# Up projection of a gated MLP in split precision: one 512-column matmul for the high weight half, and another order of weight buffers and down units

### What does this kernel compute?

```python
D_MODEL = 2048
SEQ = 256
D_FF = 5632

def conv_ffn(h, w_up, conv_w, conv_b, w_down):
    # gated MLP with centred depthwise conv (3 taps) over positions; h: [B,S,D]
    u = h @ w_up                     # [256,2048] @ [2048,11264]
    u = depthwise_conv3(u, conv_w) + conv_b
    gate, value = split(u, 2)        # 5632 channels each
    return (silu(gate) * value) @ w_down
```

### What was edited?

In the up projection, the high weight half is kept stationary for one matmul over 512 columns, the high and the low half of h side by side, into a whole bank; the low weight half takes another matmul of 256 columns into the first half of that bank. The two halves of the bank are summed at the eviction by a copy on ScalarE and an addition on VectorE. A slab now takes four banks instead of two, and the banks of the down projection are shared with it. The low half of a unit is written over its raw buffer, which is free only after TensorE's use; there are five raw and three high buffers. The down projection takes its units by pairs of column groups. Hardware loops of the MLP are written out.

```diff
-RAW = 4
-SPLIT = 2
+RAW = 5
+SPLIT = 3
...
-            by_column_group(w["w_down"][layer], done, part, (512,) * 4)
+            for pair in range(2):
+                for k in range(0, part, 4):
+                    for cg in range(2):
+                        units.append(rows(w["w_down"][layer], done + k, 4, (2 * pair + cg) * 512, 512))
...
-    c.raw = [sb(f"raw{i}", [P, UNIT]) for i in range(RAW)]
+    for i in range(RAW):
+        c.raw.append(sb(f"raw{i}", [P, UNIT]))
+        c.low.append(nc.alloc_sbuf_tensor_at(f"low{i}", [P, UNIT], F32R, offset=nc.sbuf_base - 4 * UNIT))
-    c.hh = sb("h_high", [P, KT, S], F32R)
-    c.hl = sb("h_low", [P, KT, S], F32R)
+    c.h = sb("h", [P, KT, 2, S], F32R)
+    c.hh, c.hl = c.h[:, :, 0, :], c.h[:, :, 1, :]
...
 def load_unit(c, sp, u):
     if u >= RAW:
-        sp.wait_ge(c.w_low, u - RAW + 1 + i * per)
+        sp.wait_ge(c.w_used, u - RAW + 1)
...
 # ffn, ScalarE
+                if j == 0:
+                    act.wait_ge(c.w_used, u0 + 4 * (n0 + 1))
+                    act.activation(cv[:, n0 % 2, :, :], c.psum[:, up_banks(n0), S:2 * S], ACT.Copy).then_inc(copied, 1)
...
 # ffn, VectorE (the convolution then reads v instead of the banks)
+                if j == 0:
+                    dve.wait_ge(copied, s0 + n0 + 1)
+                    dve.tensor_tensor(v[:, par, :, :], c.psum[:, up_banks(n0), 0:S], cv[:, par, :, :], ALU.add).then_inc(summed, 1)
...
 # ffn, TensorE, up
-                pe.wait_ge(conv, s0 + n0 + 1 + i)
+                if s0 + n0 >= 2:
+                    pe.wait_ge(summed, s0 + n0 - 1)
+                if g0 and n0 < 2:
+                    pe.wait_ge(taken, 2 * (g0 - 2 + 2 * n0))
...
-                            ins = three(pe, out, wh[:, k, m * P:(m + 1) * P], wl[:, k, m * P:(m + 1) * P],
-                                        c.hh[:, kt, :], c.hl[:, kt, :],
-                                        kt == 0 and m == 0, kt == 15 and m == 1, skip=True)
+                            pe.matmul(bank[:, :], wh[:, k, m * P:(m + 1) * P], c.h[:, kt, :, :].rearrange("p a n -> p (a n)"),
+                                      start=kt == 0, stop=False, skip_group_check=True)
+                            ins = pe.matmul(bank[:, 0:S], wl[:, k, m * P:(m + 1) * P], c.hh[:, kt, :],
+                                            start=False, stop=kt == 15, skip_group_check=True)
...
 # ffn, TensorE, down
-                for g in range(4):
-                    if g0 + g >= 2:
-                        pe.wait_ge(taken, 2 * (g0 + g - 1))
+                for pair in range(2):
+                    pe.wait_ge(summed, s0 + slabs - 1 + pair)
                     for q in range(per):
-                        u = u0 + 4 * slabs + g * per + q
-                        pe.wait_ge(c.w_low, u + 1)
-                        if g == 0:
-                            pe.wait_ge(lowered, s0 + 2 * (q + 1))
+                        for g in (2 * pair, 2 * pair + 1):
+                            u = u0 + 4 * slabs + pair * 2 * per + 2 * q + g % 2
+                            pe.wait_ge(c.w_low, u + 1)
+                            if g == 0:
+                                pe.wait_ge(lowered, s0 + 2 * (q + 1))
```

More of the change, by code:

```diff
@@ L115, in sb @@
         return ctx.enter_context(nc.sbuf_tensor(name, shape, dt))
-    c.bank = [ctx.enter_context(nc.psum_tensor(f"bank{i}", [P, 512], F32)) for i in range(8)]
-    c.raw = [sb(f"raw{i}", [P, UNIT]) for i in range(RAW)]
+    c.psum = ctx.enter_context(nc.psum_tensor("bank", [P, 8, 512], F32))
+    c.bank = [c.psum[:, i, :] for i in range(8)]
+    c.raw, c.low = [], []
+    for i in range(RAW):
+        c.raw.append(sb(f"raw{i}", [P, UNIT]))
+        c.low.append(nc.alloc_sbuf_tensor_at(f"low{i}", [P, UNIT], F32R, offset=nc.sbuf_base - 4 * UNIT))
     c.high = [sb(f"high{i}", [P, UNIT], F32R) for i in range(SPLIT)]
-    c.low = [sb(f"low{i}", [P, UNIT], F32R) for i in range(SPLIT)]
     c.x = sb("x", [P, TB, D])
-    c.hh = sb("h_high", [P, KT, S], F32R)
-    c.hl = sb("h_low", [P, KT, S], F32R)
+    c.h = sb("h", [P, KT, 2, S], F32R)
+    c.hh, c.hl = c.h[:, :, 0, :], c.h[:, :, 1, :]
     c.spare = nc.alloc_sbuf_tensor_at("spare", [P, 2 * KT * S], F32, offset=nc.sbuf_base - 8 * KT * S)
@@ L146, in make_core, with load_unit, split_high, split_low @@
     return c
[L152 to L156, removed]
+def load_unit(c, sp, u):
+    if u >= len(c.units):
+        return
+    src = c.units[u]
     k, n = src.shape[1], src.shape[2]
     if u >= RAW:
-        sp.wait_ge(c.w_low, u - RAW + 1 + i * per)
+        sp.wait_ge(c.w_used, u - RAW + 1)
     dst = c.raw[u % RAW][:, 0:k * n].rearrange("p (k n) -> p k n", k=k)
     sp.dma_start(dst, src).then_inc(c.arrived[u % RAW], 16)
-def split_high(c, act, u, i=0, per=0):
+def split_high(c, act, u):
     if u >= len(c.units):
         return
-    act.wait_ge(c.arrived[u % RAW], 16 * (u // RAW + 1) + i * (per // RAW * 16))
+    act.wait_ge(c.arrived[u % RAW], 16 * (u // RAW + 1))
     if u >= SPLIT:
-        act.wait_ge(c.w_used, u - SPLIT + 1 + i * per)
+        act.wait_ge(c.w_used, u - SPLIT + 1)
     n = c.units[u].shape[1] * c.units[u].shape[2]
     act.activation(c.high[u % SPLIT][:, 0:n], c.raw[u % RAW][:, 0:n], ACT.Copy).then_inc(c.w_high, 1)
-def split_low(c, dve, u, i=0, per=0):
+def split_low(c, dve, u):
     if u >= len(c.units):
         return
-    dve.wait_ge(c.w_high, u + 1 + i * per)
+    dve.wait_ge(c.w_high, u + 1)
     n = c.units[u].shape[1] * c.units[u].shape[2]
-    dve.tensor_tensor(c.low[u % SPLIT][:, 0:n], c.raw[u % RAW][:, 0:n],
+    dve.tensor_tensor(c.low[u % RAW][:, 0:n], c.raw[u % RAW][:, 0:n],
                       c.high[u % SPLIT][:, 0:n].bitcast(F32), ALU.subtract).then_inc(c.w_low, 1)
@@ L184, in split_view @@
     k, n = c.units[u].shape[1], c.units[u].shape[2]
-    return [t[u % SPLIT][:, 0:k * n].rearrange("p (k n) -> p k n", k=k) for t in (c.high, c.low)]
+    return [t[:, 0:k * n].rearrange("p (k n) -> p k n", k=k) for t in (c.high[u % SPLIT], c.low[u % RAW])]
 def load_steps(c, sp, n):
@@ L629, in ffn @@
     with st:
+        v = sb("v", [P, 2, 4, S])
         cv = sb("cv", [P, 2, 4, S])
         sg = sb("sg", [P, 2, 2, S])
-        centred, conv, silu, gated, rounded, lowered, own, taken = (sem(x) for x in (
-            "centred", "conv", "silu", "gated", "rounded", "lowered", "own", "taken"))
+        copied, summed, centred, conv, silu, gated, rounded, lowered, own, taken = (sem(x) for x in (
+            "copied", "summed", "centred", "conv", "silu", "gated", "rounded", "lowered", "own", "taken"))
         block = st.enter_context(c.nc.Block())
@@ L642, in ffn, with final_unit, up_banks, down_bank @@
         taps = c.conv[layer]
-        def columns(n, half, k, s0):
-            return c.w["w_up"][layer][k * P:(k + 8) * P, bass.ds((n + s0) * 256 + half * FF, 256)]\
-                .rearrange("(k p) n -> p k n", p=P)
+        def final_unit(slabs, g):
+            return (g // 2) * slabs + slabs - 2 + g % 2
+        def up_banks(n0):
+            return slice(0, 4) if n0 % 2 else slice(4, 8)
+        def down_bank(g, t):
+            return c.bank[(4, 0)[g // 2] + 2 * (g % 2) + t]
         @block.sync
@@ L653, in _ @@
             for u0, s0, slabs, _ in parts:
[L655 to L660, removed]
+                for j in range(6 * slabs):
                     load_unit(c, sp, u0 + j + RAW)
@@ L664, in _, with centre @@
         def _(act):
-            def centre(n0, s0, i=0):
+            def centre(n0, s0):
                 par = n0 % 2
@@ L669, in centre, with after @@
                     ch = (q // 2) * FFC + 2 * (s0 + n0) + q % 2
[L670 to L677, removed]
+                    act.activation(cv[:, par, q, :], v[:, par, q, :], ACT.Identity, bias=taps[:, 3, ch:ch + 1],
+                                   scale=taps[:, 1, ch:ch + 1]).then_inc(centred, 1)
+            def after(j, u0, s0, n0):
+                if j == 0:
+                    act.wait_ge(c.w_used, u0 + 4 * (n0 + 1))
+                    act.activation(cv[:, n0 % 2, :, :], c.psum[:, up_banks(n0), S:2 * S], ACT.Copy).then_inc(copied, 1)
+                elif j == 1:
+                    act.wait_ge(summed, s0 + n0 + 1)
+                    centre(n0, s0)
                 elif j == 2:
-                    act.wait_ge(conv, s0 + n0 + 3 + i)
+                    act.wait_ge(conv, s0 + n0 + 1)
                     g = cv[:, n0 % 2, 0:2, :]
@@ L682, in after @@
                 elif j == 3:
-                    act.wait_ge(gated, s0 + n0 + 1 + i)
-                    act.activation(c.yh[:, bass.ds(i * 2 + 2 * n0, 2), :], sg[:, n0 % 2, :, :], ACT.Copy).then_inc(rounded, 1)
+                    act.wait_ge(gated, s0 + n0 + 1)
+                    act.activation(c.yh[:, 2 * n0:2 * n0 + 2, :], sg[:, n0 % 2, :, :], ACT.Copy).then_inc(rounded, 1)
             split_high(c, act, parts[0][0] + 1)
@@ L689, in _ @@
                     split_high(c, act, u0 + j + AHEAD)
[L690 to L694, removed]
```

(92 more changed lines are left out.)

### What does the profiler show before the change?

One profiled execution on the slowest core, in us unless ns is written; L12 is line 12 of the kernel. 1 busy time (PEld: TensorE's weight loads), 2 busy tenths in 40 slices (PEclk: granted clock), 3 DMA queues, 4 the chain that ended last, 5 costly groups with the idle time before them and its releaser, 6 DMA issues. The chain is left out here.

```text
span 3769.8 us, 51011 instructions
## 1 busy us (share of the span) xinstructions
PE 3487.3 (93%) x21319; PEld 3166.1 (84%) x21319; DVE 1914.3 (51%) x2401; ACT 1554.6 (41%) x1746; POOL 0.2 (0%) x4
## 2 busy tenths in 40 slices
PE   7998999999999999998999999979789897799987
PEld 6778999989979979887998999968679776688866
DVE  5665554555544444445554554554544445444444
ACT  4444543444444333344543443443333334433433
POOL 0000000000000000000000000000000000000000
PEclk9999999999999999999999999989879998898998
DMA  5434566566554546444555555535416344353433
GB/s 197 153 113 157 178 201 201 179 204 198 182 178 149 185 145 196 153 143 155 181 186 190 181 188 188 182 134 190 155 59 189 134 135 160 111 177 115 150 103 134
DMA packets 444972, 613.30 MB, mean 163 GB/s; under 512 B 11634, under 2 KB 323000, under 8 KB 443377
## 3 DMA queue, kind: packets, MB, share of 16 engines
q1 hardware_dynamic: 441328, 604.35, 48.8%
q10 hardware_dynamic: 3456, 6.29, 0.5%
HBM read 608.45 MB, written 8.44 MB: 164 GB/s over the span
## 5 line engine op out<-in xcount | busy, mean ns | idle before, releaser
L179 DVE TENSOR_TENSOR low<-raw,high 128x2048 fp32r<-128x2048 f32 (+6 forms) x560 | 1243.7, 2221 | 1514.7 <-ACT high L171 1514.6
L171 ACT ACTIVATE high<-raw 128x2048 fp32r<-128x2048 f32 (+6 forms) x560 | 1040.6, 1858 | 1796.3 <-PE bank L198 1769.7
L196 PE MATMUL bank<-h_high,high 128*128 128x256 f32 x3584 | 1016.8, 284 | 14.5 <-DVEq L743 6.8
L197 PE MATMUL bank<-h_low,high 128*128 128x256 f32 x3584 | 1016.2, 284 | 0.0
L198 PE MATMUL bank<-h_high,low 128*128 128x256 f32 x3584 | 1016.2, 284 | 0.0
L196 PEld LDWEIGHTS bank<-h_high,high 128*128 128x128 f32 x3584 | 690.1, 193 | 16.5 <-issue 9.1
L197 PEld LDWEIGHTS bank<-h_low,high 128*128 128x128 f32 x3584 | 690.1, 193 | 0.2
L198 PEld LDWEIGHTS bank<-h_high,low 128*128 128x128 f32 x3584 | 690.1, 193 | 0.0
L196 PE MATMUL bank<-high,h_high 128*128 128x512 f32 (+7 forms) x1600 | 559.1, 349 | 24.4 <-PEq L379 11.8
L198 PE MATMUL bank<-high,h_low 128*128 128x512 f32 (+7 forms) x1600 | 556.0, 347 | 0.0
L197 PE MATMUL bank<-low,h_high 128*128 128x512 f32 (+7 forms) x1600 | 554.8, 347 | 0.0
(11 more groups left out here) (235 smaller groups left out, 1847.8 us busy)
## 6 DMA issues: line engine op xcount, KB each, us to landing
raw<-in_w_up SPq DMA_DIRECT2D x176, 1024.0 KB, 5.0
raw<-in_w_down SPq DMA_DIRECT2D x88, 1024.0 KB, 5.0
raw<-in_b_w_qkv SPq DMA_DIRECT2D x72, 1024.0 KB, 5.0
raw<-in_w_in SPq DMA_DIRECT2D x32, 1024.0 KB, 5.0
raw<-in_w_out SPq DMA_DIRECT2D x32, 1024.0 KB, 5.1
raw<-in_w_in SPq DMA_DIRECT2D x32, 820.0 KB, 4.5
raw<-in_a_w_qkv SPq DMA_DIRECT2D x24, 1024.0 KB, 5.2
raw<-in_b_w_o SPq DMA_DIRECT2D x24, 1024.0 KB, 5.0
```

What stands on the lines that cost most here:

```text
L171: act.activation(c.high[u % SPLIT][:, 0:n], c.raw[u % RAW][:, 0:n], ACT.Copy).then_inc(c.w_high, 1)
L179: dve.tensor_tensor(c.low[u % SPLIT][:, 0:n], c.raw[u % RAW][:, 0:n], c.high[u % SPLIT][:, 0:n].bitcast(F32), ALU.subtract).then_inc(c.w_l ...
L196: pe.matmul(out, lh, rh, start=start, stop=False, skip_group_check=skip)
L197: pe.matmul(out, lh, rl, start=False, stop=False, skip_group_check=skip)
```

### How fast was the old version?

| | |
|---|---|
| median of 3 runs | 3773.38 us (3770.24 to 3773.93) |
| the profiled execution | 3771.66 us, its span 3769.8 us |
| TensorE busy | 3487.3 us, 93% of the span, 21319 matmuls |
| VectorE busy | 1914.3 us, 51% |
| ScalarE busy | 1554.6 us, 41% |
| mean granted TensorE clock | 0.959 |
| matmuls h_high x high (line 196) | 3584, of which the up projection has 16 in each of its 176 units |
| TensorE busy between 880 and 1000 us (inside the first MLP) | 120.00 of 120.00 us, granted clock 1.00 |
| VectorE and ScalarE busy in the same stretch | 65.70 and 51.66 us |
| DMA share and rate in the same stretch | 0.57, 184 GB/s |

### What did the forecast say?

TensorE was taken to bound the MLP, through the distances between matmul starts. From 3773.4 us, minus 36, 10 and 2, came 3725 us, and 3723 us with a little from the third high buffer; range 3702 to 3742 us.

### Faster or slower?

Faster: a run takes 1.5% less time than it did.

| | before | after |
|---|---|---|
| median | 3771.81 us (4 runs, 3767.43 to 3773.93) | 3712.98 us (4 runs, 3707.10 to 3720.59) |
| ratio to before | | 0.9847, 95% interval 0.9825 to 0.9868 |
| profiled span | 3769.8 us | 3713.3 us |
| TensorE busy, matmuls | 3487.3 us, 21319 | 3453.4 us, 18503 |
| VectorE, ScalarE busy | 1914.3, 1554.6 us | 1968.9, 1587.2 us |

What follows compares the result with a forecast made beforehand.

Steps and rivals of the forecast that it cites:

- TensorE sets the pace in the MLP, and the price is the distance between starts: MLP: TensorE is busy throughout at full clock, VectorE and ScalarE about half, so time is the sum of matmul start distances.
- the added eviction work: Up projection's eviction: one more operation per slab of 22 us, on engines half idle, adds nothing to the kernel's time.
- A k step from 0.359 to 0.346 us, 36 us in all: Up projection: each k step gets 13 ns shorter with the 512-column matmul; over 2816 steps 36 us less.
- The two waits for y_low, 10 us: MLP down projection: paired units delay the first use of the last slab's y_low, so two 5.1 us waits go, 10 us.
- 2 us for the semaphore at the entries of the MLPs: Start of each MLP: of the 6.8 us of waits for the semaphore, 2 us are saved.
- The third high buffer counts as nothing, with 2 us for a little gain in other projections: Weight splits: one unit more slack counts as nothing; a little gain in other projections takes 3725 to 3723 us.
- The way to a slower kernel: Outside up and down projections: weights run one unit less ahead; 0.2 us at each of 296 units, 59 us; slower 0.03.

### Why the prediction held, and which of its terms did not

The forecast was 3723 us, with a range of 3702 to 3742 us; the kernel took 3713 us, 3772 before. The main cause, and the largest of three, is the one that was forecast: in the up projection the high weight half multiplies both halves of h in one matmul of 512 columns instead of two of 256. With that alone put back, as two matmuls of 256 columns with everything else as changed, the kernel took 3738.2 us, 25 us more, and the up stretches of the first MLP had their old lengths to 0.01 us. The other two causes were put back in the same way: the old order of the down units cost 12.5 us, two high buffers for three 21 us. The terms of the forecast's sum were off in both directions, and their errors cancelled in part, which is luck: 9 us too much for the matmuls, too little for the waits, and nothing for the third high buffer in the first mixer, which became 10.2 us shorter.

**TensorE sets the pace in the MLP, and the price is the distance between starts.** Right. It was busy throughout each up stretch before and after, and the added eviction work cost nothing: with the eviction as changed but the matmuls as before, VectorE was busy for 114 us instead of 104 in an up stretch, which took 184.31 us in both.

**A k step from 0.359 to 0.346 us, 36 us in all.** (One k step is the product of one 128 x 128 weight block; it was three matmuls and is two.) The mechanism was right, the size was not: 26.9 us, of which the spacing makes 25.6. The forecast took the distances of pure streams, 0.2267 us for 512 columns and 0.1197 us for 256, and added them. In the mixed stream that held in part 1 of each MLP (346.7 ns a pair) and failed in parts 2 and 3 (353.3 ns), which make up 1792 of the 2816 steps: only half of the 13 ns was gained there. What decided it was the way in: parts 2 and 3 follow the down matmuls without a gap. With a pause of 0.3 us added before them the pairs went to 346.7 ns, the up stretches became 9.9 us shorter, and the kernel took 3705.0 us, 8 us less than the change itself, though single executions of the two overlap. What inside the engine keeps the two spacings apart is open.

**The two waits for y_low, 10 us.** Right that the paired order removes them: with the order alone put back both waits of 5.1 us returned. Too small in size: with the order put back the down projection of the third part, which has these waits, was 14.6 us longer over both MLPs in the trace, and the medians were 12.5 us apart. (From before to after it became 17 us shorter; 2.4 us of that did not return with the order.) The forecast left out what follows a wait. TensorE had run at full clock; after 5.1 us idle the granted clock was half, and matmuls of 512 columns started 0.43 us apart, for 5.6 us behind one of the two waits and 4.1 us behind the other. The Trainium skill says, in "TensorE: Matmul & The Clock Gate" under "Part 1: The HAM clock gate", that the throttled state is the default and that activity releases it; the trace agrees, with 0.70 of the clock granted over the 10 us behind the wait and 1.00 after that.

**2 us for the semaphore at the entries of the MLPs.** This was read wrongly from the waits: they went from 6.8 to 5.9 us. In the trace before, VectorE gave that semaphore only 0.09 and 0.45 us after the engines had met at the change of stage, which is what ends the waits now; so little more than half a us hung on it.

**The third high buffer counts as nothing, with 2 us for a little gain in other projections.** This step failed. (ScalarE rounds each weight unit into a high buffer, and VectorE takes the low half from it.) The kernel with two high buffers took 3734.2 us, 21 us more. Of that, 12 us lay in the first mixer, 3 us behind the MLPs, and 5 us in one up stretch that fell into the slow spacing after a first unit partly at half clock; no run shows that the buffers have to do with those 5 us. In the first mixer's projection the rounding of a unit had to wait for TensorE to finish the unit two places earlier; the low half waited for the rounding, the rotary work of VectorE stood behind the low half in its program, and TensorE waited for it before its transposes: 8.6 us in five waits, each of which ended 0.10 to 0.15 us after the last of the rotary work. With a third buffer VectorE ended that work on the first column group at 76.1 us instead of 81.1 us, ahead of the transposes at 80.3 us, and those waits were gone. The other 1.7 us of the 10.2 us by which the mixer became shorter are not accounted for. The forecast looked at the MLP, where slack was worth nothing, and not at the other users of the same buffers, though their waits stood in the list of waits of the kernel before.

**The way to a slower kernel: raw buffers held until TensorE has used them, a wait of 0.2 us per unit.** It did not happen. Loads landed 5.1 us after issue instead of 5.0, and the second mixer, with 96 units, took 675.1 us instead of 675.4. What the later release costs with fewer raw buffers no run shows.

### What carries over to other kernels?

Where TensorE is saturated, count the fixed cost per matmul from the distances between starts (13 ns here) and give each stationary operand as many columns as a bank holds; but measure the mixed stream that results, as it need not keep the sum of the pure distances. When a shared buffer count changes, read the waits of every stage that uses those buffers, not only of the stage that the change is for. A wait on a saturated TensorE is priced with the slow clock behind it: two waits of 5.1 us cost 7.6 and 6.9 us here.

### What did the runs show of the hardware?

At the full clock (2.4 GHz level, granted 1.00) a stream of 256-column matmuls, each with its own weights, starts every 120.0 ns, and one of 512 columns every 226.7 ns, the same 13.3 ns above 256 / 2.4 and 512 / 2.4. The Trainium skill, "TensorE: Matmul & The Clock Gate", section "Back-to-back issue gap", gives N / 2.4 + 2.5 ns for the isolated gap and says that in a stream of weight loads and matmuls the spacing is set by both operations; the traces here show 11 ns more than that formula at both widths, and for this kernel the measured distances decide. No run here changes the weight loads, so whether they make up the 11 ns is open.

A stream that alternates 512 and 256 columns had two steady spacings at the same clock: 346.7 ns a pair on average (230 and 117, or in some stretches 230 to 233 and 112 to 118 in turn), or 353.3 ns a pair, a pattern that repeats over three pairs (233, 241 and 236 ns after the 512-column matmuls, 117, 120 and 113 after the others). After the first unit it never changed within a stretch of 24 to 32 units. All 12 stretches entered straight from the down matmuls, in the changed kernel and in those with the old order or two high buffers, took the slow one; all 4 entered after the added pause took the fast one; of 8 entered from idle at the start of an MLP 7 took the fast one. What decided the eighth is not known.
